# Sample states with blocked queries stationary and two pairs of banks, prompt rows normed between the heads, norm gain in ACT's copy, queries without padding

## The chip, the core and the metric

The kernel runs on one core of a Trainium2 chip. A core has a matrix engine (PE, TensorE, with its weight loads listed as PEld), a vector engine (DVE), a scalar engine (ACT), a general engine (POOL, GpSimd) and a queue that issues transfers (SP), each with an instruction stream of its own; they wait for each other by semaphores. A matrix multiplication holds a stationary operand of up to 128 rows by 128 columns in PE and moves the other through it; the rows are the channels that are summed over. The metric is the device time of one execution in microseconds (us).

## The reference, cut

One step of a decoder layer for a prompt of 512 tokens and 8 sample sequences of 8 tokens each. The stage in question is the gated recurrence (4 heads of 128 by 128 channels) for prompt and samples, and behind it the prompt's block-sparse attention:

```python
def step(s, inp):                        # _hgrn2_scan, one chunk
    qb, fb, kb, vb = inp
    b = jnp.cumsum(fb, axis=2)
    o_inter = jnp.einsum('nhtk,nhkv->nhtv', qb * jnp.exp(b), s)
    ...
    o = o_inter + jnp.einsum('nhts,nhsv->nhtv', attn, vb)
    b_last = b[:, :, -1:, :]
    s_new = (jnp.exp(b_last[:, :, 0, :])[..., None] * s
             + jnp.einsum('nhsk,nhsv->nhkv', kb * jnp.exp(b_last - b), vb))
    return s_new, o

# _hgrn2_branch
o = _rmsnorm(o, gain) * jax.nn.silu(g_raw.reshape(n, t, A_HEADS, A_VDIM))

# _moba_prompt: 8 heads of 64 channels
s_own = jnp.einsum('bhqd,bhkd->bhqk', qf, own_k)       # masked, then softmax with the chosen past block
```

For the samples the state `s` of each of the 8 sequences and 4 heads is read from memory, applied to the queries and written back renewed. `_rmsnorm` divides each row of 128 by its root mean square and multiplies by `gain`, one value a channel. With 512 tokens every past block of the prompt is chosen, so its attention is causal over all keys.

## The kernel before, in words

Every engine's program is written out by hand, and nothing reorders it: the order in the code is the order on the engine, and semaphores say what waits. Tiles are parts of one buffer, `arena`; PE writes into eight banks, `ps[0]` to `ps[7]`.

The recurrence of the prompt runs in 4 tiles of 128 tokens (`PT_` = 4; a fifth tile, 64 rows, holds the samples; `NT` = 5). PE makes the last products of queries and keys (L1046, L1049), turns the decayed keys (L1059, L1060), and then for each prompt tile the state's change (L1067) and the outputs (L1076, L1078), while DVE carries the state along (L1685, L1687). ACT copies the outputs to `oa` (L715) and squares them (L709). Meanwhile POOL multiplies the gate rows `ag` by the norm gain (L522).

Then come the sample states, head by head (L1081 to L1102). PE multiplies the values by the 64 by 64 attention of the samples (L1086), then for each of the 8 sequences its old state, which is stationary, by that sequence's 8 query columns (L1089): the result stands with channels on rows, so ACT copies it (L720) and PE turns it (L1095) before ACT copies it to `oa` (L722). Then PE forms the new states' products in banks 2 and 3 (L1100) from values that DVE has spread over the sequences (`vbd`, L1692). DVE scales the old states (L1697) and adds the products (L1702). POOL stores the new state (L531) and loads the state of the head after next (L535), since two buffers are there; the loads of heads 0 and 1 are issued long before.

When all four heads are done, DVE makes the norm factors with ACT (L1708, L727, L1710) and multiplies the 20 pieces of `oa` (5 tiles, 4 heads) by factor and gate (L1716). PE turns the 20 pieces (L1109), ACT copies them to `oaT` (L731). PE turns 20 pieces of queries and 20 of keys (L1118), and ACT copies each (L740 to L743). The prompt's queries lie in two tiles of 128 rows, `qT` with the even heads on rows 0 to 63 and `qT_odd` with the odd heads on rows 64 to 127, and POOL clears the other 64 rows of each (L541, L543).

The prompt's scores run in 32 steps, 4 query tiles by 8 heads. A step has on PE the scores of one head and query tile (L1130: stationary 128 queries, moving 128 to 512 keys, two instructions), the turns of the probabilities of the step before (L1138, one for each key tile) and the products with the values of two steps before (L1147, two for each key tile). DVE masks (L1727) and finds the maxima (L1729, L1731), ACT makes the exponentials (L750), DVE copies the turned ones (L1738). Query tile 0 has one key tile and query tile 3 has four.

The few lines on which the order rests:

```python
MM(o[:, n * TS:(n + 1) * TS], st0[h % 2][:, n, :], aq[:, h, SEQ + n * TS:SEQ + (n + 1) * TS], ...)   # L1089
pe.wait_ge(so_ev, h + 1)                                                                              # ACT's copy
TR(ps[6 + h % 2][0:NSMP, 0:P], soS[h % 2], ident).then_inc(so2_mm, 1)                                 # L1095
if h:
    pe.wait_ge(sn_r, h)                                                                               # DVE's add
```

Of the kernel before, what the change touches and what calls it, by code (L numbers as in the profile page):

```python
# [17 lines left out]
ALU = mybir.AluOpType  # L18
ACT = mybir.ActivationFunctionType
# [3 lines left out]
P = 128  # L23
# [66 lines left out]
def bass_hybrid_step(nc, x_prompt, x_sample, c_prompt, c_sample, cache_k, cache_v, state_hgrn, page_table,  # L90
# [6 lines left out]
    with ExitStack() as ctx:  # L97
# [40 lines left out]
        vbd = part(arena, SC + 7168, NSEQ, 128)  # L138
# [6 lines left out]
        qT_odd = part(arena, XR + 1024, 4, SEQ)  # L145
# [46 lines left out]
        gainv = part(arena, XR + 4992, 128)  # L192
# [22 lines left out]
        soS = [part(arena, XR + 4864 + 64 * i, 64) for i in range(2)]  # L215
# [8 lines left out]
        def S_(*names):  # L224
            return [sem(n) for n in names]
# [15 lines left out]
        for what, slot in zip(plan, slots):  # L241
# [8 lines left out]
        in_mm, in_ev, zeroed = S_("in_proj_done", "in_proj_copied", "tails_zeroed")  # L250
# [36 lines left out]
        so2_mm, nrm = S_("so_turn_done", "norm_scale")  # L287
# [86 lines left out]
        def rows(t):  # L374
            return P if t < PT_ else NSMP
# [103 lines left out]
        def _(g):  # L479
            g.wait_ge(h_r, KD)  # L480
            g.wait_ge(h_a, KD)
            g.dma_start(gainv, hgrn_norm.to_broadcast([P, P])).then_inc(attn_in, 16)
# [35 lines left out]
            g.wait_ge(in_ev, 16 + 4 * NT)  # L518
            g.wait_ge(attn_in, 16)
# [20 lines left out]
            g.wait_ge(oa_r, 1)  # L540
            g.memset(qT[64:128, :, 0:SEQ], 0.0).then_inc(zeroed, 1)  # L541
            g.drain()
            g.memset(qT_odd[0:64], 0.0).then_inc(zeroed, 1)  # L543
            g.drain()
# [88 lines left out]
        def _(act):  # L633
# [84 lines left out]
            for h in range(AH):  # L718
                act.wait_ge(so_mm, h + 1)
                act.activation(soS[h % 2], ps[4 + h % 2][:, 0:NSMP], ACT.Copy).then_inc(so_ev, 1)  # L720
                act.wait_ge(so2_mm, h + 1)
                act.activation(oa[0:NSMP, PT_, h * P:(h + 1) * P], ps[6 + h % 2][0:NSMP, 0:P], ACT.Copy).then_inc(so_t, 1)  # L722
                act.drain()
                head_squares(NSMP, PT_, (h,))
            act.drain().then_inc(hs_r, 1)
            act.wait_ge(hq_r, 1)
            act.activation(hss[:, :], hss[:, :], ACT.Sqrt).then_inc(hq_r, 1)  # L727
            for t in range(NT):
                act.wait_ge(oat_mm, t + 1)
                r = rows(t)  # L730
                act.activation(oaT[:, :, t * P:t * P + r], ps[t % 2][:, 0:4 * r].rearrange("p (k t) -> p k t", t=r),  # L731
                               ACT.Copy).then_inc(oat_r, 1)
            for u in range(2 * NT):
                x, t = (qT, kT)[u // NT], u % NT
                r = rows(t)
                act.wait_ge(qkt_mm, u + 1)
                cols = slice(t * P, t * P + r)
                src = ps[2 + u % 2][:, 0:4 * r].rearrange("p (k t) -> p k t", t=r)
                if u < PT_:
                    act.activation(qT[0:64, :, cols], src[0:64], ACT.Copy)  # L740
                    act.activation(qT_odd[64:128, :, cols], src[64:128], ACT.Copy).then_inc(qkt_r, 1)
                else:
                    act.activation(x[:, :, cols], src, ACT.Copy).then_inc(qkt_r, 1)  # L743
# [202 lines left out]
        def _(pe):  # L946
# [134 lines left out]
            for h in range(AH):  # L1081
                pe.wait_ge(s0_in2[h % 2], 16 * (h // 2 + 1))
                if h >= 2:
                    pe.wait_ge(so_ev, h - 1)
                o = ps[4 + h % 2]
                MM(o[:, 0:NSMP], ai[0:NSMP, PT_, h * P:(h + 1) * P], attnT[0:NSMP, h, SEQ:T], start=True, stop=False,  # L1086
                   skip_group_check=True)
                for n in range(NSEQ):
                    ins = MM(o[:, n * TS:(n + 1) * TS], st0[h % 2][:, n, :], aq[:, h, SEQ + n * TS:SEQ + (n + 1) * TS],  # L1089
                             start=False, stop=(n == NSEQ - 1), skip_group_check=True)  # L1090
                ins.then_inc(so_mm, 1)
                pe.wait_ge(so_ev, h + 1)
# [10 lines left out]
            pe.wait_ge(oa_r, 1)  # L1103
            for t in range(NT):
                if t >= 2:
                    pe.wait_ge(oat_r, t - 1)
                r = rows(t)
                for k in range(4):
                    ins = TR(ps[t % 2][:, k * r:(k + 1) * r], oa[0:r, t, k * P:(k + 1) * P], ident[0:r, 0:r])  # L1109
                ins.then_inc(oat_mm, 1)  # L1110
            pe.wait_ge(rope_r, 2)
            for u in range(2 * NT):
                x, t = (bq, bk)[u // NT], u % NT
                r = rows(t)
                if u >= 2:
                    pe.wait_ge(qkt_r, u - 1)
                for k in range(4):
                    ins = TR(ps[2 + u % 2][:, k * r:(k + 1) * r], x[0:r, t, k * P:(k + 1) * P], ident[0:r, 0:r])  # L1118
                ins.then_inc(qkt_mm, 1)
            pe.wait_ge(qkt_r, 2 * NT)  # L1120
            pe.wait_ge(oat_r, NT)

            pe.wait_ge(zeroed, 2)
# [27 lines left out]
            pe.wait_ge(attn_in, 32)  # L1151
# [370 lines left out]
        def _(v):  # L1522
# [154 lines left out]
            decayed_keys(AH - 1)  # L1677
            for c in range(PT_):
# [10 lines left out]
            for h in range(AH):  # L1689
                if h:  # L1690
                    v.wait_ge(sn_mm, h)
                TT(vbd[0:NSMP, :, :], ai[0:NSMP, PT_, h * P:(h + 1) * P].unsqueeze(1).to_broadcast([NSMP, NSEQ, P]),  # L1692
                   C["seqmask"][0:NSMP, :].unsqueeze(2).to_broadcast([NSMP, NSEQ, P]), ALU.mult).then_inc(vb_r, 1)
# [6 lines left out]
                for k in range(2):  # L1700
                    x = st1[h % 2][:, 4 * k:4 * k + 4, :]
                    ins = TT(x, x, ps[2 + k][:, :].rearrange("p (n c) -> p n c", c=P), ALU.add)  # L1702
                ins.then_inc(sn_r, 1)

            v.wait_ge(o_ev, PT_)
            v.wait_ge(so_t, AH)
            v.wait_ge(hs_r, 1)
            TSC(hss[:, :], hss[:, :], 1.0 / P, EPS, ALU.mult, ALU.add).then_inc(hq_r, 1)  # L1708
            v.wait_ge(hq_r, 2)
            v.reciprocal(hss[:, :], hss[:, :])  # L1710
            v.drain()
            v.wait_ge(rope_r, 3)
            for t in range(NT):
                for h in range(AH):
                    r, cols = rows(t), slice(h * P, (h + 1) * P)
                    STT(oa[0:r, t, cols], oa[0:r, t, cols], hss[0:r, t * AH + h:t * AH + h + 1], ag[0:r, t, cols],  # L1716
                        ALU.mult, ALU.mult)
            v.drain().then_inc(oa_r, 1)
            v.wait_ge(attn_in, 32)
# [30 lines left out]
            v.wait_ge(qkt_r, 2 * NT)  # L1750
# [494 lines left out]
```

## Time and profile before

| | us |
|---|---|
| median of three runs | 1603.9 (1603.85 to 1604.98) |
| the profiled execution | 1601.64 |
| its span, first to last instruction | 1599.8 |
| PE busy / DVE / ACT / POOL in the span | 1429.8 / 487.2 / 377.4 / 266.5 |
| mean granted clock of PE | 0.944 of full speed |

A granted clock of 1.00 is 2.4 GHz and 0.50 is 1.2 GHz; PE has these two levels. In the profile a floating-point multiplication of this kernel is two matrix instructions on PE, a turn is one. A row of a timeline merges equal instructions that follow each other; the time of a matrix instruction includes its way through PE, so two that follow each other overlap, and the difference of the starts is what one costs in a row of them. The chain of waits names, from the last instruction back, what released each step.

### The profile page before, as it was taken

Reading aid. Unit: us, or ns where it says so; the run is one execution under the profiler, and the core shown is the slowest. Engines: PE = TensorE matmul, PEld = TensorE weight load, DVE = VectorE, ACT = ScalarE, POOL = GpSimd, SP = SyncE. Lnnn points to the kernel's source line nnn. Section 1 sums busy time; section 2 is a strip of 40 time slices with the busy share of each in tenths; the row PEclk is TensorE's granted clock in tenths of the full one; section 3 lists DMA queues with packets and bytes.
Section 4 is the critical chain, followed back from the end, with each engine's and each line's share of the span. In section 5 each row is a group of like instructions: output and inputs, shape, how many; then the busy total and the mean of one; then the engine's idle time right before and its main releaser. Section 6 shows DMA issues by size and latency. Waiting matters only on the chain.

```text
span 1599.8 us, 39297 instructions
## 1 busy us (share of the span) xinstructions
PE 1429.8 (89%) x16284; PEld 932.9 (58%) x16284; DVE 487.2 (30%) x1041; ACT 377.4 (24%) x929; POOL 266.5 (17%) x353
## 2 busy tenths in 40 slices
PE   3899999977878888799999959999999999999980
PEld 2676555565557666667774545555555555555540
DVE  0202575654574342530112261111111111111116
ACT  2211334431434433530001221111111111111113
POOL 0000223632012000001000001222222222222210
PEclk8799999985899999999999978999999999999995
DMA  9775111123019988887100095999999999999934
GB/s 340 249 262 184 53 53 53 53 80 85 7 26 291 307 283 266 260 262 268 45 20 1 27 345 189 367 380 376 354 363 360 380 366 379 378 376 375 365 133 173
DMA packets 188145, 365.37 MB, mean 228 GB/s; under 512 B 13899, under 2 KB 55117, under 8 KB 187478
## 3 DMA queue, kind: packets, MB, share of 16 engines
q1 hardware_dynamic: 174758, 340.05, 59.8%
q0 software_dynamic: 13296, 24.07, 5.2%
q8 instruction: 62, 1.02, 0.3%
q14 instruction: 29, 0.24, 0.0%
HBM read 358.53 MB, written 22.41 MB: 238 GB/s over the span
## 4 chain that ended last, share of the span: by engine, by line
PE 82%; DVE 5%; ACT 3%; DMA 3%; issue 2%; DVEq 2%; SPq 1%; ACTq 1%; POOL 0%; POOLq 0%
PE bank L1469 22%; PE bank L1492 11%; PE bank L1014 9%; PE bank L1007 4%; PE bank L1192 4%; PE bank L1316 4%; PE bank L1358 3%; PE bank L1478 2%; PE bank L1327 2%; PE bank L1196 2%; PE bank L1283 2%; PE bank L1213 2%; PE bank L1046 2%; DMA arena<-in_w_ada_dram 2%; PE bank L1451 1%
## 5 line engine op out<-in xcount | busy, mean ns | idle before, releaser
L1469 PE MATMUL bank<-arena 128*32 128x256 f32 x6336 | 357.7, 382 | 1.4 <-DVE arena L2111 0.8
L1469 PEld LDWEIGHTS bank<-arena 128*32 128x32 f32 x6336 | 204.5, 111 | 138.3 <-issue 10.4
L1492 PE MATMUL bank<-arena 128*32 128x256 f32 x3168 | 184.6, 381 | 0.0
L2120 DVE COPY arena<-bank 128x256 f32<-128x256 f32 x99 | 42.1, 425 | 417.0 <-PE bank L1469 417.0
L597 POOL DMA_INDIRECT y_rows<-arena,cur_s x99 | 98.5, 995 | 279.2 <-issue 144.4
L1014 PE MATMUL bank<-arena 128*128 128x512 f32 x320 | 141.2, 596 | 0.0
L1492 PEld LDWEIGHTS bank<-arena 128*32 128x32 f32 x3168 | 96.3, 110 | 65.8 <-issue 5.5
L899 ACT ACTIVATE arena<-bank 128x128 f32<-128x128 f32 x99 | 27.4, 276 | 351.3 <-PE bank L1478 351.3
L1014 PEld LDWEIGHTS bank<-arena 128*128 128x128 f32 x320 | 59.5, 190 | 68.4 <-issue 67.8
L510 POOL TENSOR_TENSOR arena<-arena 128x512 f32<-128x512 f32 (+1 forms) x28 | 43.7, 1562 | 199.6 <-ACT arena L682 198.2
L1213 PE MATMUL bank<-cst,arena 128*128 128x128 f32 x512 | 63.2, 282 | 13.1 <-DVEq L1757 5.1
L905 ACT ACTIVATE arena<-bank 128x256 f32<-128x256 f32 x99 | 37.9, 383 | 145.0 <-PE bank L1492 145.0
L1213 PEld LDWEIGHTS bank<-cst,arena 128*128 128x128 f32 x512 | 58.1, 145 | 20.6 <-issue 7.1
L1007 PE MATMUL bank<-arena 128*128 128x288 f32 x256 | 66.9, 421 | 1.2 <-DVE arena L1559 0.9
L1192 PE MATMUL bank<-arena 128*128 128x288 f32 x256 | 66.4, 413 | 0.0
L1316 PE MATMUL bank<-arena 128*128 128x288 f32 x256 | 63.5, 407 | 0.4 <-DVEq L1827 0.4
L585 POOL DMA_INDIRECT arena<-h_rows,cur_g x32 | 32.3, 1010 | 168.1 <-issue 168.1
L1007 PEld LDWEIGHTS bank<-arena 128*128 128x128 f32 x256 | 50.2, 199 | 15.4 <-DVE arena L1559 1.1
L672 ACT ACTIVATE arena<-bank 128x512 f32<-128x512 f32 (+1 forms) x36 | 18.5, 514 | 169.2 <-PE bank L1014 94.9
L1192 PEld LDWEIGHTS bank<-arena 128*128 128x128 f32 x256 | 47.4, 190 | 17.1 <-issue 4.9
L1316 PEld LDWEIGHTS bank<-arena 128*128 128x128 f32 x256 | 48.7, 190 | 13.7 <-DVEq L1827 0.5
L1358 PE MATMUL bank<-arena 128*128 128x512 f32 x128 | 55.9, 593 | 0.0
(346 smaller groups left out, 1758.6 us busy)
## 6 DMA issues: line engine op xcount, KB each, us to landing
arena<-in_w_gate_dram SPq DMA_DIRECT2D x33, 2048.0 KB
arena<-in_w_up_dram SPq DMA_DIRECT2D x33, 2048.0 KB, 15.9
arena<-in_w_down_dram SPq DMA_DIRECT2D x33, 2048.0 KB, 16.9
arena<-in_cache_k_dram SPq DMA_DIRECT2D x128, 256.0 KB, 4.0
arena<-in_cache_v_dram SPq DMA_DIRECT2D x128, 256.0 KB, 3.7
arena<-in_w_ada_dram SPq DMA_DIRECT2D x12, 2048.0 KB, 11.3
arena<-in_w_in_dram SPq DMA_DIRECT2D x9, 2048.0 KB, 11.7
out_dram<-arena POOLq DMA_DIRECT2D x8, 512.0 KB, 3.5
```

The costliest lines, as they stand in the source:

```text
L510: g.tensor_tensor(kdec[v % 2][:, 0:cols], af[:, h, 0:cols], diff[v % 2][:, 0:cols], ALU.mult)\
L597: g.indirect_dma_start(out=y_quarters, in_=yj[par][q], in_offset=None, out_offset=bass.IndirectOffsetOnAxis(ap=cur_s[par][:, q:q + 1], axi ...
L905: act.activation(yj[par][q], ps[6 + q % 2][:, 0:256], ACT.Copy).then_inc(yA, 1)
L1007: ins = MM(ps[in_bank[u]][:, 0:T // 2], w[:, k, m * P:(m + 1) * P], hT[:, k, cols], start=(k == 0), stop=(k == KD - 1))
L1014: ins = MM(ps[in_bank[u]][0:rows(v), :], hT[:, k, v * P:v * P + rows(v)], w[:, k, :], start=(k == 0), stop=(k == KD - 1))
L1192: ins = MM(ps[2 * (c % 2)][:, 0:T // 2], ga_w[m % 2][k // 4][:, k % 4, :], hT[:, k, cols], start=(k == 0), stop=(k == KD - 1))
L1213: ins = TR(ps[hp][:, 256 * lo + hi:256 * lo + 256:2], keys[:, n, hp, P * (2 * hi + lo):P * (2 * hi + lo + 1)], ident)
L1316: ins = MM(bank[:, 0:T // 2], w[:, k, (m % 4) * P:(m % 4 + 1) * P], hT[:, k, cols], start=(k == 0), stop=(k == KD - 1))
L1358: ins = MM(ps[banks[u % 3]][:, :], merged[:, k, t * P:t * P + P], w[:, k, :], start=(k == 0), stop=(k == KD - 1))
L1469: ins = MM(ps[2 + q % 2][ROWS * m:ROWS * m + ROWS, 0:256], xgT[par][:, k, ROWS * q:ROWS * q + ROWS], w[:, k, 256 * (m % 2):256 * (m % 2) + ...
L1492: ins = MM(ps[6 + q % 2][ROWS * m:ROWS * m + ROWS, 0:256], hid[q][:, c, ROWS * half:ROWS * half + ROWS], w[:, 2 * half + c, DQ * m:DQ * m ...
L2120: CP(gu[q], ps[2 + q % 2][:, 0:256]).then_inc(gu_ev, 1)
```

## The change

It has four parts.

**Sample states.** The operands of L1089 change places: the queries are stationary, blocked so that for sequence n only its 8 columns of 64 are set (`qbd`, cleared once by DVE and filled for each head by a copy), and the old state moves, 128 columns. The result stands with tokens on rows and all sequences add up in one bank, so the copy `soS` and the turn back leave. `vbd` has two buffers, and the new-state products of odd heads go to banks 0 and 1 instead of 2 and 3. PE waits for DVE's add of two heads before instead of one.

**Prompt rows normed in between.** DVE blocks head 0 while it still carries the prompt's state; the norm of the 16 prompt pieces stands behind head 0's add, that of the sample's four behind head 3's. PE turns the prompt pieces between heads 1 and 2.

**Norm gain.** POOL's multiplication of `ag` and the load of the gain leave; ACT's copy of the turned pieces multiplies by the gain, which then lies on rows.

**Queries unpadded.** `qT_odd` and POOL's clears leave. A head's scores use the 64 rows that hold its channels, of queries and keys alike. The turned keys are copied by DVE instead of ACT, and queries and keys have two banks each.

PE's order in the states of heads 0 and 1, before (waits in brackets are semaphores):

```order
L1086 MATMUL bank4<-arena 128x64 [waits state_in0,state_ready]
L1089 MATMUL bank4<-arena 128x8 x8
L1095 MATMUL bank6<-cst,arena 64x128 [waits so_copied]
L1100 MATMUL bank2<-arena 128x512 [waits v_blocked]
L1100 MATMUL bank3<-arena 128x512
L1086 MATMUL bank5<-arena 128x64 [waits state_in1]
L1089 MATMUL bank5<-arena 128x8 x8
L1095 MATMUL bank7<-cst,arena 64x128 [waits so_copied]
L1100 MATMUL bank2<-arena 128x512 [waits new_state_ready,v_blocked]
L1100 MATMUL bank3<-arena 128x512
```

The same place now, up to the first turns of the prompt rows (L1098 turns; `oa_ready` is DVE's norm):

```order
L1084 MATMUL bank4<-arena 64x128 [waits v_and_q_blocked,state_in0,state_ready]
L1086 MATMUL bank4<-arena 64x128 x8
L1089 MATMUL bank2<-arena 128x512
L1089 MATMUL bank3<-arena 128x512
L1084 MATMUL bank5<-arena 64x128 [waits o_copied,v_and_q_blocked,state_in1]
L1086 MATMUL bank5<-arena 64x128 x8
L1089 MATMUL bank0<-arena 128x512
L1089 MATMUL bank1<-arena 128x512
L1098 MATMUL bank6<-cst,arena 128x128 [waits oa_ready]
```

The turn in each head is gone, and so is the wait for the add of head 0 within head 1; a wait for the prompt's norm has come behind head 1.

DVE's order at the end of the states before (`ebl` holds the decays, `hss` the norm factors):

```order
L1692 TENSOR_TENSOR arena<-arena,cst 64x1024 [waits new_state_product]
L1697 TENSOR_TENSOR arena<-arena,ebl 128x1024 [waits state_out1,state_in1]
L1702 TENSOR_TENSOR arena<-arena,bank2 128x512 [waits new_state_product]
L1702 TENSOR_TENSOR arena<-arena,bank3 128x512
L1708 TENSOR_SCALAR hss<-hss 128x20 [waits o_squares,so_turned_copied,o_copied]
L1710 RECIPROCAL hss<-hss 128x20 [waits o_std]
L1716 SCALAR_TENSOR_TENSOR arena<-arena,hss 128x128 [waits rope_ready]
```

DVE's order now, from head 0's state to the add of head 1:

```order
L1708 TENSOR_TENSOR arena<-arena,ebl 128x1024 [waits state_in0]
L1713 TENSOR_TENSOR arena<-arena,bank2 128x512 [waits new_state_product]
L1713 TENSOR_TENSOR arena<-arena,bank3 128x512
L1719 TENSOR_SCALAR hss<-hss 128x16 [waits o_squares,o_copied]
L1721 RECIPROCAL hss<-hss 128x16 [waits o_std]
L1726 SCALAR_TENSOR_TENSOR arena<-arena,hss 128x128 x16
L1683 TENSOR_TENSOR arena<-arena,cst 64x1024 [waits new_state_product]
L1685 COPY arena<-arena 128x8x8
L1708 TENSOR_TENSOR arena<-arena,ebl 128x1024 [waits state_in1]
L1713 TENSOR_TENSOR arena<-arena,bank0 128x512 [waits new_state_product]
L1713 TENSOR_TENSOR arena<-arena,bank1 128x512
```

The norm of the prompt rows has moved from behind the last head to between the adds of heads 0 and 1, with the blocking of head 2 behind it.

The diff, cut:

```diff
+        vbd = [part(arena, SC + 7168, NSEQ, 128), part(arena, QF + 2304 + 1152, NSEQ, 128)]
+        qbd = [part(arena, QF + 2304 + 576 * i, NSEQ, 72) for i in range(2)]
+        qbd64 = [part(arena, QF + 2304 + 576 * i, NSEQ, NSMP) for i in range(2)]
...
@@ gpsimd
-            for r, t0, t1 in ((P, 0, PT_), (NSMP, PT_, NT)):
-                o = ag[0:r, t0:t1, :].rearrange("p t (h c) -> p (t h) c", c=P)
-                g.tensor_tensor(o, o, gainv[0:r, :].unsqueeze(1).to_broadcast([r, (t1 - t0) * AH, P]), ALU.mult)
-            g.drain().then_inc(rope_r, 1)
...
-            g.memset(qT[64:128, :, 0:SEQ], 0.0).then_inc(zeroed, 1)
...
-            g.memset(qT_odd[0:64], 0.0).then_inc(zeroed, 1)
...
@@ scalar
+            def take_oa(t):
+                act.wait_ge(oat_mm, t + 1)
...
+                act.activation(oaT[:, :, t * P:t * P + r], ps[6 + t % 2][:, 0:4 * r].rearrange("p (k t) -> p k t", t=r),
+                               ACT.Copy, scale=colv[:, 72:73]).then_inc(oat_r, 1)
+
+            sample_rows(0)
+            sample_rows(1)
+            for t in range(PT_):
+                take_oa(t)
+            sample_rows(2)
+            sample_rows(3)
...
@@ tensor
+            def sample_state(h):
+
                 pe.wait_ge(s0_in2[h % 2], 16 * (h // 2 + 1))
...
+                o = ps[4 + h % 2][0:NSMP, 0:P]
+                MM(o, attnT[0:NSMP, h, SEQ:T], ai[0:NSMP, PT_, h * P:(h + 1) * P], start=True, stop=False)
+                for n in range(NSEQ):
+                    ins = MM(o, qbd64[h % 2][:, n, :], st0[h % 2][:, n, :], start=False, stop=(n == NSEQ - 1))
+                ins.then_inc(so_mm, 1)
                 for k in range(2):
-                    ins = MM(ps[2 + k][:, :], kdT[0:NSMP, h, PT_, :], vbd[0:NSMP, 4 * k:4 * k + 4, :].rearrange("p n v -> p (n v)"),
+                    ins = MM(ps[2 - 2 * (h % 2) + k][:, :], kdT[0:NSMP, h, PT_, :], vbd[h % 2][0:NSMP, 4 * k:4 * k + 4, :].rearrange("p n v -> p (n v)"),
                              start=True, stop=True)
                 ins.then_inc(sn_mm, 1)
...
+            sample_state(0)
+            sample_state(1)
+            pe.wait_ge(oa_r, 1)
+            for t in range(PT_):
+                turn_oa(t)
+            sample_state(2)
+            sample_state(3)
+            pe.wait_ge(oa_r, 2)
+            turn_oa(PT_)
...
-                    MM(ps[s_ % 2][:, 0:(i + 1) * P], (qT, qT_odd)[h % 2][:, h // 2, i * P:(i + 1) * P],
-                       kT[:, h // 2, 0:(i + 1) * P], start=True, stop=True).then_inc(sc_mm, 1)
+                    rr = slice(64 * (h % 2), 64 * (h % 2) + 64)
+                    MM(ps[s_ % 2][:, 0:(i + 1) * P], qT[rr, h // 2, i * P:(i + 1) * P],
+                       kT[rr, h // 2, 0:(i + 1) * P], start=True, stop=True).then_inc(sc_mm, 1)
@@ vector
+            v.wait_ge(kt_mm, AH)
+            v.memset(arena[:, QF + 2304:QF + 2304 + 1152], 0.0)
...
+            block(1)
+            new_state(0)
             v.wait_ge(o_ev, PT_)
+            head_rows(range(PT_), 1)
+            block(2)
+            new_state(1)
+            block(3)
+            new_state(2)
+            new_state(3)
             v.wait_ge(so_t, AH)
...
+            head_rows((PT_,), 2)
             for t in range(NT):
...
+                r = rows(t)
+                v.wait_ge(qkt_mm, 2 * t + 2)
+                CP(kT[:, :, t * P:t * P + r], ps[t % 2][:, 0:4 * r].rearrange("p (k t) -> p k t", t=r)).then_inc(kT_r, 1)
```

`block(h)` is the spread of the values (the former L1692) and the copy of 64 query columns into `qbd`; `new_state(h)` is the former L1697 to L1702; `head_rows` is the former L1708 to L1716 for the tiles that it is given.

## Rows read from the trace of the kernel before

**Rows 1.** Stretches: bounds, length, each engine's busy us (count), PEclk, DMA share, GB/s.

```profile
345.00:356.00 11.00, 9.55 (x77) 8.98 (x76) 3.00 (x12) 7.17 (x28) 0.00 (x0) 0.96 0.00 0
359.50:396.00 36.50, 28.18 (x74) 17.30 (x73) 17.40 (x36) 4.86 (x17) 6.06 (x7) 0.50 0.34 93
396.30:400.30 4.00, 4.00 (x19) 3.30 (x20) 0.00 (x0) 1.98 (x4) 3.09 (x2) 0.50 0.00 0
400.50:409.70 9.20, 5.61 (x42) 4.03 (x40) 0.00 (x0) 8.20 (x16) 0.86 (x2) 1.00 0.09 26
414.10:427.60 13.50, 12.91 (x49) 9.74 (x48) 9.55 (x35) 3.98 (x16) 0.00 (x0) 0.50 0.00 1
427.80:472.00 44.20, 39.75 (x244) 27.98 (x243) 34.04 (x89) 14.41 (x42) 0.00 (x0) 1.00 0.00 1
```

**Rows 2.** Chain of waits from the first sample state to the first score: start, us, what.

```profile
356.72 0.43 PE bank L1086 x2
...
371.93 0.69 PE bank L1086 x2
...
396.31 4.31 PE bank L1109 x20
...
409.76 0.50 PE bank L1130 x2
```

**Rows 3.** Timeline around POOL's gain product: start, us, engine, line, operation, operands, idle before.

```profile
328.77 5.85 POOL L522 TENSOR_TENSOR arena<-arena 128x2048 f32<-128x2048 f32 x2 [0.31 <-issue]
328.94 4.54 DVE L1633 TENSOR_TENSOR arena<-arena 64x64 f32<-64x64 f32 x1
332.09 0.33 PE L1049 MATMUL bank<-arena 128*64 128x64 f32 x2
333.60 0.69 DVE L1627 TENSOR_TENSOR arena<-bank,arena 128x512 f32<-128x512 f32 x1
```

**Rows 4.** Timeline of PE and DVE, 345 to 391 us; rows*columns of a stationary operand.

```profile
345.82 1.06 PE L1067 MATMUL bank<-arena 128*128 128x128 f32 x8
...
363.47 1.29 DVE L1702 TENSOR_TENSOR arena<-arena,bank 128x512 f32<-128x512 f32 x2 [4.36 <-PE bank L1100]
364.68 1.21 DVE L1692 TENSOR_TENSOR arena<-arena,cst 64x1024 f32<-64x1024 f32 x1
...
367.93 3.78 PE L1100 MATMUL bank<-arena 64*128 64x512 f32 x4
...
390.08 0.17 DVE L1708 TENSOR_SCALAR hss<-hss 128x20 f32<-128x20 f32 x1
...
390.89 5.33 DVE L1716 SCALAR_TENSOR_TENSOR arena<-arena,hss 128x128 f32<-128x128 f32 x20
```

**Rows 5.** Timeline of PE in the scores: starts of tiles 1 to 3, steps within.

```profile
420.00 1.17 PE L1130 MATMUL bank<-arena 128*128 128x256 f32 x2
...
423.71 1.17 PE L1130 MATMUL bank<-arena 128*128 128x256 f32 x2
424.67 0.64 PE L1138 MATMUL bank<-cst,arena 128*128 128x128 f32 x2
425.10 0.95 PE L1147 MATMUL bank<-arena 128*128 128x64 f32 x4
425.85 1.17 PE L1130 MATMUL bank<-arena 128*128 128x256 f32 x2
...
434.00 0.86 PE L1130 MATMUL bank<-arena 128*128 128x384 f32 x2
...
449.72 1.08 PE L1130 MATMUL bank<-arena 128*128 128x512 f32 x2
...
467.04 0.66 PE L1138 MATMUL bank<-cst,arena 128*128 128x128 f32 x4
```

**Rows 6.** Timeline of PE in the first norm's turns: 128-row turns and one of 64.

```profile
45.94 0.37 PE L990 MATMUL bank<-cst,arena 64*128 64x64 f32 x1
...
47.28 0.37 PE L990 MATMUL bank<-cst,arena 64*128 64x64 f32 x1
```

More of the change, by code:

```diff
@@ L214, in bass_hybrid_step @@
         pages = sb("pages", 128, I32)
-        soS = [part(arena, XR + 4864 + 64 * i, 64) for i in range(2)]
         jobs_v = part(arena, BQ + 2304, NP).bitcast(I32)
@@ L717, in _, with sample_rows @@
                 head_squares(P, c, range(AH))
-            for h in range(AH):
+            act.drain().then_inc(hs_r, 1)
+            act.wait_ge(hq_r, 1)
+            act.activation(hss[:, 0:PT_ * AH], hss[:, 0:PT_ * AH], ACT.Sqrt).then_inc(hq_r, 1)
+            def sample_rows(h):
                 act.wait_ge(so_mm, h + 1)
-                act.activation(soS[h % 2], ps[4 + h % 2][:, 0:NSMP], ACT.Copy).then_inc(so_ev, 1)
-                act.wait_ge(so2_mm, h + 1)
-                act.activation(oa[0:NSMP, PT_, h * P:(h + 1) * P], ps[6 + h % 2][0:NSMP, 0:P], ACT.Copy).then_inc(so_t, 1)
+                act.activation(oa[0:NSMP, PT_, h * P:(h + 1) * P], ps[4 + h % 2][0:NSMP, 0:P], ACT.Copy).then_inc(so_t, 1)
@@ new lines, in _ @@
+            sample_rows(0)
[4 more added lines that the diff above has]
+            sample_rows(3)
+            act.drain().then_inc(hs_r, 1)
+            act.wait_ge(hq_r, 3)
+            act.activation(hss[:, PT_ * AH:], hss[:, PT_ * AH:], ACT.Sqrt).then_inc(hq_r, 1)
+            take_oa(PT_)
+            for t in range(NT):
+                r = rows(t)
+                act.wait_ge(qkt_mm, 2 * t + 1)
+                act.activation(qT[:, :, t * P:t * P + r], ps[2 + t % 2][:, 0:4 * r].rearrange("p (k t) -> p k t", t=r),
+                               ACT.Copy).then_inc(qkt_r, 1)
@@ L1150, in _ @@
             pe.wait_ge(ob_r, PT_)
-            pe.wait_ge(attn_in, 32)
+            pe.wait_ge(attn_in, 16)
             for t in range(PT_):
@@ L1688, in _, with new_state @@
                 v.drain().then_inc(s_up, 1)
[L1689 to L1693, printed above, removed]
+                if c == 0:
+                    block(0)
+            def new_state(h):
                 v.wait_ge(s0_in2[h % 2], 16 * (h // 2 + 1))
@@ L1701, in _, with head_rows @@
                     x = st1[h % 2][:, 4 * k:4 * k + 4, :]
-                    ins = TT(x, x, ps[2 + k][:, :].rearrange("p (n c) -> p n c", c=P), ALU.add)
+                    ins = TT(x, x, ps[2 - 2 * (h % 2) + k][:, :].rearrange("p (n c) -> p n c", c=P), ALU.add)
                 ins.then_inc(sn_r, 1)
-            v.wait_ge(o_ev, PT_)
-            v.wait_ge(so_t, AH)
[L1707 to L1712, printed above, removed]
-            for t in range(NT):
[L1714 to L1719, printed above, removed]
+            def head_rows(tiles, step):
+                cols = slice(AH * tiles[0], AH * (tiles[-1] + 1))
+                v.wait_ge(hs_r, step)
+                TSC(hss[:, cols], hss[:, cols], 1.0 / P, EPS, ALU.mult, ALU.add).then_inc(hq_r, 1)
+                v.wait_ge(hq_r, 2 * step)
+                v.reciprocal(hss[:, cols], hss[:, cols])
+                v.drain()
+                for t in tiles:
+                    for h in range(AH):
+                        r, cols = rows(t), slice(h * P, (h + 1) * P)
+                        STT(oa[0:r, t, cols], oa[0:r, t, cols], hss[0:r, t * AH + h:t * AH + h + 1], ag[0:r, t, cols],
+                            ALU.mult, ALU.mult)
+                v.drain().then_inc(oa_r, 1)
+            v.wait_ge(in_ev, 16 + 4 * NT)
+            block(1)
+            new_state(0)
+            v.wait_ge(o_ev, PT_)
+            head_rows(range(PT_), 1)
[4 more added lines that the diff above has]
+            new_state(3)
+            v.wait_ge(so_t, AH)
+            head_rows((PT_,), 2)
+            for t in range(NT):
+                r = rows(t)
+                v.wait_ge(qkt_mm, 2 * t + 2)
+                CP(kT[:, :, t * P:t * P + r], ps[t % 2][:, 0:4 * r].rearrange("p (k t) -> p k t", t=r)).then_inc(kT_r, 1)
+            v.wait_ge(attn_in, 16)
             NU = PT_ * BH
@@ L1748, in _ @@
                     v.drain()
-            v.wait_ge(qkt_r, 2 * NT)
+            v.wait_ge(qkt_r, NT)
+            v.drain()
             v.memset(arena[:, BQ:BQ + 2048], 0.0)
```

86 lines of the change are left out of this document (29 added, 57 removed).

## The prediction

> **What bounds the kernel now.** I read the stretch table with the granted clock first [rows 1], then the chain of work [rows 2], then the timeline of each engine between 326 and 472 us, since every edit lies there. From 356.7 us, where PE begins the first sample state, to 409.76 us, where the first prompt score starts, the chain is serial: per head PE applies the old state (L1086, L1089), ACT copies, PE turns (L1095), PE forms the new state (L1100), then DVE adds, POOL stores and loads head 2's or 3's state; afterwards DVE norms all rows, PE turns them, then turns queries and keys [rows 2]. The clock of PE was 1.2 GHz from 359.5 to 400 us although PE was busy for 28 of the first 36.5 us, and 2.4 GHz after 4 us of turns without a gap [rows 1]. In the scores it was 1.2 GHz from 414 us, in query tile 0, to 427.6 us, in the middle of tile 1, and 2.4 GHz for the rest of tile 1 and for tiles 2 and 3 [rows 1].
>
> **The gain product leaves POOL.** It takes 5.85 us, and DVE's little add of 64 by 64 beside it takes 4.54 us [rows 3]. That is not on the path in full: PE is still on its last product, to 332.09 + 0.33 = 332.4 us, and DVE takes that product at 333.60 us [rows 3]. So 1.1 us at most, and part of it goes since PE then works at 1.2 GHz until about 345.8 us whenever it starts (0.96 in the mean of the 11 us from 345, so the lower level for their first 0.9) [rows 1]. I take 0.5, ends 0 and 1.1. The scale in ACT's copy is the same copy with an operand: nothing. DVE's new clearing of 1152 columns lies between its last keys and the first state product, where it waits for PE; blocking head 0 (1.21 us [rows 4] and a copy) lies under PE's prompt outputs. POOL's two clears and ACT's split copies go.
>
> **Sample states, prompt norm between.** Head 0 starts at 356.2. Its price: 16 instructions of 128 columns against 128 rows cost 2.0 at 2.4 GHz, by 8 in 1.06 [rows 4]; the new-state products took 3.78 at 1.2 GHz [rows 4], so 1.9 at 2.4; the first pair 0.3. Together 4.2, and 7.8 at 1.2 GHz (16 at 0.21, by 19 turns in 4.00 us [rows 1], 3.78, 0.5). The copy and the turn back, some 0.9 a head, leave. The new instructions use all 128 rows, so I let heads 0 and 1 keep 2.4 GHz: done at 360.4 and 364.6.
> DVE adds head 0 (1.29 [rows 4]) until 361.7, then norms the prompt rows. Before, factors and 20 products took 390.08 to 396.3 us, 6.2 [rows 2, 4]; 16 take 4 x 0.27 less, 5.1: 366.8. Queued behind that on DVE are blocking head 2 (1.21 and 0.25) and head 1's state (1.21 and 1.29): 370.9. PE, which waits for the norm from 364.6, turns the 16 prompt pieces at 1.2 GHz in 3.4: 370.2. Head 2 is then done by 374.4 or 378.0 at either level. Head 3 cannot start: its load is issued after head 1's add, and before, that took from 363.47 + 1.29 = 364.8 to 371.9 us, 7.2 [rows 2, 4]: 378.1. PE has idled, so 7.8: 385.9. Add 1.3, the norm of the sample rows 6.2 - 16 x 0.27 = 1.9: 389.1.
> Then 44 turns. Before, queries and keys took 9.2 us at 2.4 GHz, with ACT busy 8.2 of them [rows 1]; with four banks and DVE on the keys PE sets the pace: at 1.2 GHz for 4 us, as the turns before them did, then at 2.4 for 2.2, and 0.5 for the last copy: first score at 395.8 in place of 409.76. **This part gains 14.0.** With everything at 2.4 GHz it would be 19; with everything at 1.2 GHz, 7.
>
> **Queries unpadded.** L1130 has the same count and the same columns, but only 64 of 128 rows. Rows of PE with 64 rows: L1100, back to back for 3.78 us in each of four heads [rows 4], is most of what PE did in the stretch from 359.5 us, and the clock never rose there; turns with 128 rows had it back after 4 us, and the padded scores got it back in tile 1 [rows 1]. So I price the unpadded scores by the stretch that they resemble, the one with 64 rows, though only L1130, 0.96 of a step of 2.14 us in tile 1 [rows 5], has 64 rows here. Tile 0 does less on PE than before, so the drop at its middle stays; what is lost is the return. **Scores at 1.2 GHz throughout:** a step of tile 1 is 0.96 + 0.43 + 0.75 = 2.14 with PE never idle [rows 5]; columns make it 3.2 in tile 2 and 4.27 in tile 3. The first two steps of a tile still turn the tile before, so eight steps are 16.2, 24.5 and 33.1, together 73.8, against 14.0, 15.7 and 17.3 between the tile starts of rows 5, 47.0: +26.8, and 0.4 in what follows.
> Besides, each step now goes from 128 rows to 64 and back. The one place where PE did that without waiting: four turns and one of 64 rows every 1.34 us [rows 6], where 4 x 0.21 + 0.11 would be 0.95; so 0.38 for there and back at 1.2 GHz. PE has no idle time to hide it in 24 steps: +9.1 (ends 0 and 12). The Trainium skill says the same in TensorEngine Tiling (Array Packing), Key Properties: a change of tiling mode drains TensorE; without that rule and row the sum would be 9.1 less. **Scores +36.3.**
>
> **Sum.** 1601.6 (the profiled execution, span 1599.8) - 14.0 + 36.3 = 1623.9. The median lies 2.3 above the profiled time, so 1626.2. Nothing behind gives time back: the stages after the scores follow PE, and the values' loads wait for the last prompt output. By the ends of the costs: 1603.9 + 27.2 - 19 = 1612 and 1603.9 + 39.2 - 7 = 1636.
>
> **Rivals.** *The clock returns in tile 1 as before*, since PE is busy all the same. For it: PE is without a gap in tile 1 at 1.2 GHz. Against: the 36 us of L1100 and its like. Then the 14.0 stand and only the changes of rows cost, hidden under waits for ACT except in tile 3, some 2: 1592. The Trainium skill has it so: TensorE: Matmul & The Clock Gate, What's actually happening, ties the clock to how busy PE has recently been and nowhere to rows; by that rule this rival holds. The trace speaks against it, with PE busy 28.2 of 36.5 us at 0.50 [rows 1].
> *The clock returns late.* Between the two; the change breaks even when it returns some 22 steps into the 32, near the end of tile 2 (tile 1 loses 5, tile 2 12): 1595 to 1620.
> *The state part doesn't overlap as written*: the load of head 3 and DVE's queue eat all the gain, and the scores are slow: 1640. Against: the turn back and the waits for ACT do leave.
>
> **How the numbers follow.** Slow scores 0.80, clock back in tile 1 0.13, late 0.05, no overlap 0.02. Faster by over 0.2% (about what a measurement tells from no change) is the second and a third of the third, 0.15; within 0.2% 0.02; slower 0.83. The range takes the first with its ends and the slow part of the third: 1606 to 1635.
>
> **What would show it.** Right: first score near 396 us; granted clock 0.50 from tile 0's middle to the last score; eight steps of tile 3 in some 33 us where they took 17.3 [rows 5]; PE idle before head 3 until its load lands; no DVE add of 4.5 us. Wrong: a clock of 1.00 in tiles 2 and 3, or a score stage no longer than before.

## The result, and the profile after

The changed kernel takes 1624.1 us in the median, the kernel before 1603.9: a ratio of 1.012 (95% interval 1.010 to 1.014), slower by 20.3 us where 22.3 were forecast. The profiled execution of the changed kernel took 1619.3 us with a span of 1617.4; the four executions lie between 1619.3 and 1627.9, so it is the shortest of them.

By marks on PE, the two profiled executions differ like this (before: 332.35 first turned key, 356.72 and 409.76 as in [rows 2]):

| stretch | before, us | after, us | difference | forecast |
|---|---|---|---|---|
| start to PE's first turned keys | 332.35 | 326.80 | -5.6 | 0 |
| to the first sample state | 24.4 | 22.9 | -1.5 | -0.5 |
| to the first prompt score | 53.0 | 38.9 | -14.1 | -13.5 |
| to the first turn of the outputs | 63.1 | 99.3 | +36.2 | +36.3 |
| to the end of the span | 1127.0 | 1129.5 | +2.5 | 0 |

The first and the last row are not put down to the change. The first turned keys start at 330.3 to 332.4 us in the other traces below, of kernels with and without the edits ahead of that point, and the last stretch, the same code in all, takes 1126.4 to 1132.7 us. Without these two the difference is +20.6, which is that of the medians.

The same stretches in the windows of the kernel after (columns as in [rows 1]): states, the first 4.4 us of the scores, the rest of the scores, and what follows up to the sample keys.

```profile
349.69:388.63 38.94, 28.64 (x148) 20.76 (x149) 22.78 (x47) 11.52 (x32) 6.62 (x8) 0.82 0.34 94
388.63:393.02 4.39, 2.15 (x12) 1.40 (x12) 2.83 (x12) 2.27 (x7) 0.00 (x0) 1.00 0.00 2
393.02:487.90 94.88, 93.64 (x292) 63.30 (x293) 44.78 (x124) 18.41 (x59) 0.00 (x0) 0.50 0.00 1
487.90:495.33 7.43, 3.77 (x16) 3.00 (x17) 6.51 (x17) 2.39 (x4) 7.19 (x9) 0.72 0.73 147
```

The third row is the loss: PE is busy for 93.64 of 94.88 us, and the granted clock is 0.50 (1.2 GHz) throughout, where before it was back at 427.7 us for the rest of the scores [rows 1].

PE in the states and the first scores of the kernel after (timeline, columns as in [rows 4]):

```profile
350.05 1.96 PE L1086 MATMUL bank<-arena 128*64 128x128 f32 x16
351.94 1.98 PE L1089 MATMUL bank<-arena 64*128 64x512 f32 x4
...
360.32 1.09 PE L1098 MATMUL bank<-cst,arena 128*128 128x128 f32 x8 [2.23 <-DVEq L1728]
...
371.17 0.69 PE L1084 MATMUL bank<-arena 64*64 64x128 f32 x2 [4.02 <-DMA arena<-in_state_hgrn_dram]
371.78 3.67 PE L1086 MATMUL bank<-arena 128*64 128x128 f32 x16
375.39 2.25 PE L1089 MATMUL bank<-arena 64*128 64x512 f32 x4
...
381.40 6.67 PE L1118 MATMUL bank<-cst,arena 128*128 128x128 f32 x40
388.63 0.49 PE L1131 MATMUL bank<-arena 64*128 64x128 f32 x4 [0.56 <-ACT arena L734]
```

Heads 0 to 2 run at 2.4 GHz (the 16 instructions with the state in 1.96 us each), and head 3 waits 4.02 us for its load and then starts at 1.2 GHz (3.67 us), as the prediction had it. The prompt turns were put at 1.2 GHz and ran at 2.4 (8 in 1.09 us), and head 3 was put at 1.2 GHz to its end, but its last products are mostly at 2.4 again (2.25 us).

A step of query tile 1 and one of tile 3 of the kernel after, with the starts of tiles 2 and 3 and the turn behind the last score:

```profile
406.36 1.22 PE L1131 MATMUL bank<-arena 64*128 64x256 f32 x2
407.51 0.69 PE L1139 MATMUL bank<-cst,arena 128*128 128x128 f32 x2
407.99 0.95 PE L1148 MATMUL bank<-arena 128*128 128x64 f32 x4
408.88 1.22 PE L1131 MATMUL bank<-arena 64*128 64x256 f32 x2
...
418.93 1.65 PE L1131 MATMUL bank<-arena 64*128 64x384 f32 x2
...
446.50 2.07 PE L1131 MATMUL bank<-arena 64*128 64x512 f32 x2
...
464.02 2.07 PE L1131 MATMUL bank<-arena 64*128 64x512 f32 x2
...
468.67 2.07 PE L1131 MATMUL bank<-arena 64*128 64x512 f32 x2
...
479.96 1.11 PE L1139 MATMUL bank<-cst,arena 128*128 128x128 f32 x4
```

A step of tile 1 takes 408.88 - 406.36 = 2.52 us where the padded one took 2.14 at the same clock [rows 5], and a step of tile 3 takes 468.67 - 464.02 = 4.65 where the forecast by columns was 4.27: 0.38 more in both, the price taken for the two changes of row mode from [rows 6].

### The profile page after: what moved, and what is told of

It reads as the page before. It is cut to its first block, busy times and chain, and to the rows that moved or that the text cites. A ratio compares the mean times of both kernels' runs of the same rounds, so it can differ in the third digit from the quotient of the medians.

```text
span 1617.4 us, 39286 instructions
## 1 busy us (share of the span) xinstructions
PE 1457.4 (90%) x16280; PEld 951.2 (59%) x16280; DVE 487.4 (30%) x1053; ACT 372.6 (23%) x917; POOL 256.5 (16%) x348
## 4 chain that ended last, share of the span: by engine, by line
PE 84%; DVE 5%; DMA 3%; ACT 3%; issue 2%; DVEq 1%; SPq 1%; ACTq 1%; POOL 0%; POOLq 0%
PE bank L1470 22%; PE bank L1493 11%; PE bank L1006 9%; PE bank L1193 4%; PE bank L999 4%; PE bank L1317 4%; PE bank L1359 3%; PE bank L1131 2%; PE bank L1479 2%; PE bank L1328 2%; PE bank L1197 2%; PE bank L1284 2%; PE bank L1038 2%; PE bank L1148 2%; PE bank L1214 2%
## 5 line engine op out<-in xcount | busy, mean ns | idle before, releaser
L891 ACT ACTIVATE arena<-bank 128x128 f32<-128x128 f32 x99 | 27.3, 276 | 351.0 <-PE bank L1479 351.0
L1317 PEld LDWEIGHTS bank<-arena 128*128 128x128 f32 x256 | 48.7, 190 | 13.7 <-DVEq L1855 0.5
```

Source lines behind the costliest of these rows:

```text
L1317: ins = MM(bank[:, 0:T // 2], w[:, k, (m % 4) * P:(m % 4 + 1) * P], hT[:, k, cols], start=(k == 0), stop=(k == KD - 1))
```

## The experiments

The theory: once PE has fallen to 1.2 GHz in query tile 0, scores with 64 rows keep it from getting 2.4 GHz back. Its rivals: the clock goes by how busy PE is and the loss comes from the new start of the scores; or it is the changes between row modes, not the rows. "Stretch" below is from the first score to the first turn of the outputs.

**Padding back in the changed kernel, and only the padding taken out of the kernel before.** In a_padded the changed kernel has its two padded query tiles again:

```diff
-                    MM(ps[s_ % 2][:, 0:(i + 1) * P], qT[rr, h // 2, i * P:(i + 1) * P], kT[rr, ...
+                    MM(ps[s_ % 2][:, 0:(i + 1) * P], (qT, qT_odd)[h % 2][:, h // 2, i * P:(i + 1) * P], kT[:, ...
```

> The changed kernel with the two padded query tiles and POOL's clears back; everything else as changed. Theory A (the 64 rows of the scores keep PE at 1.2 GHz once it has fallen there): the stretch from the first score to the first turn of the outputs is some 63 us as before, where it was 99.3 after the change, granted clock 1.00 from the middle of query tile 1 on; 1624 - 36 = 1588 us. Theory B (the clock stays low because the scores now start from another state: two turns' worth of waiting less ahead of them): still about 99 us and 1624 us.

Measured: 1587.0 us, a ratio to before of 0.990 (0.988 to 0.993); the stretch is 64.5 us. b_unpadded is the kernel before with the edit turned round (`[rr]` for `[:]`):

> The kernel before with one edit: the scores use the 64 rows of their head; the padded tiles are still made. Theory A: granted clock 0.50 from tile 0 to the last score, the stretch of the scores 99 us in place of 63.1, and 1604 + 36 = 1640 us. Theory B: the clock comes back in tile 1 as before; only the changes between 128 and 64 rows cost, 0 to 9 us: 1604 to 1613 us.

Measured: 1641.0 us, 1.024 (1.022 to 1.027); the stretch is 99.5 us. The windows of the two, a_padded up to the return of the clock and behind it, then b_unpadded:

```profile
395.40:405.50 10.10, 9.60 (x35) 7.25 (x35) 6.77 (x28) 3.09 (x13) 0.00 (x0) 0.50 0.00 1
405.60:455.40 49.80, 42.45 (x263) 30.19 (x262) 38.30 (x101) 15.69 (x48) 0.00 (x0) 1.00 0.00 1
```

```profile
412.90:509.60 96.70, 95.22 (x298) 64.41 (x297) 46.05 (x130) 18.92 (x61) 0.00 (x0) 0.50 0.00 1
```

The loss comes with the 64-row scores alone, whatever state they start from; whether by the rows or by the changes of row mode that come with them is the next question. The rest of the change is worth 1604 - 1587 = 17 us.

**Rows or changes of row mode?** b_rows65 multiplies 65 rows in every score of the kernel before, so that no row mode changes:

```diff
-                    MM(..., (qT, qT_odd)[h % 2][:, h // 2, i * P:(i + 1) * P], kT[:, h // 2, 0:(i + 1) * P], ...
+                    rr = (slice(0, 65), slice(0, 65))[h % 2]
+                    MM(..., (qT, qT_odd)[h % 2][rr, h // 2, i * P:(i + 1) * P], kT[rr, h // 2, 0:(i + 1) * P], ...
```

This run, b_switch, b_dummy128, b_dense and b_unpad23 are one execution each. Measured: 1633.1 us, stretch 90.4 us, both a little over what was expected. Its window, and two steps of tile 1 at 1.2 GHz:

```profile
411.10:499.00 87.90, 85.74 (x299) 65.53 (x297) 46.25 (x130) 19.20 (x62) 0.00 (x0) 0.50 0.00 1
```

```profile
427.44 1.17 PE L1131 MATMUL bank<-arena 65*128 65x256 f32 x2
...
429.57 1.17 PE L1131 MATMUL bank<-arena 65*128 65x256 f32 x2
```

A step takes 429.57 - 427.44 = 2.13 us, that of the padded scores (2.14), so the price of changing row mode isn't in it, and the clock still never came back. So fewer rows by themselves are enough. One thing besides the rows differs: the odd heads multiply 64 rows of zeros and a single channel. That zeros in PE hold the clock down is not likely, since the second half of b_dense below, whose stationary operand has one value a row that is not zero, got 2.4 GHz back, but no run separates it in the scores. The other half is b_switch, where a product of 64 rows and one column follows each padded score, and its control b_dummy128 with 128 rows:

```diff
+                    MM(ps[7][:, 0:1], qT[0:64, h // 2, i * P:(i + 1) * P], kT[0:64, h // 2, 0:1], start=True, stop=True)
```

> The kernel before, padded, with one product of 64 rows and a single column added behind each score (32 in all, into an unused bank; its result is not used). If the rows count (theory A): the clock comes back near the middle of tile 1 as before, and the stretch grows by the changes alone, at most 32 times 0.38: 63 to 75 us. If it is the changes between row modes that keep the clock down: 0.50 to the end, and a step of tile 3 near 4.7 us as after the change.

> The control of b_switch: the kernel before with the same one-column product behind each score, but of 128 rows, so that the row mode never changes (its result is not used). If the changes of row mode are what held the clock down in b_switch (back at 485 us, in tile 3, where before it was back at 427.7): back in tile 1 here, the stretch of the scores 63 to 67 us, 1604 to 1608 us. If the added product with its load of weights does it: 0.50 into tile 3 here too, the stretch 85 to 94 us, 1626 to 1635 us.

Measured: b_switch 1635.2 us, stretch 94.0 us, the clock back at 485.0 us in tile 3; b_dummy128 1607.2 us, stretch 69.0 us (63 to 67 were expected), back at 440.0 us, in the first step of tile 2. The windows at the lower level and behind it, of b_switch and of b_dummy128:

```profile
413.40:484.90 71.50, 71.50 (x241) 52.02 (x240) 34.48 (x101) 14.19 (x48) 0.00 (x0) 0.50 0.00 1
485.00:503.20 18.20, 17.72 (x115) 13.38 (x114) 11.42 (x25) 4.67 (x12) 0.00 (x0) 1.00 0.00 0
```

```profile
412.71:440.00 27.29, 27.04 (x115) 25.21 (x115) 16.20 (x57) 7.26 (x28) 0.00 (x0) 0.50 0.00 1
440.10:477.60 37.50, 35.38 (x241) 28.79 (x239) 28.21 (x69) 11.59 (x32) 0.00 (x0) 1.00 0.00 1
```

Here the expectation of my theory was wrong: with all rows in the scores the changes of mode alone put the return off by 44 us against the control (71.5 us at 0.50 and 27.3), and the small product in the control puts it off by 13.7 us (27.3 us at 0.50 where before had 13.65). It isn't rows against changes: each of them by itself keeps the clock down for longer, and in the changed kernel both are there. Only with the long steps of tile 3 did the clock return in b_switch; in the changed kernel, with the scores at half the rows, it did not.

**Rows in a stream without gaps.** b_dense puts 12 products of 64 rows and 512 columns, then 12 of 128 rows, into the wait ahead of the turns:

```diff
+            pe.wait_ge(so_t, AH)
+            pe.wait_ge(rope_r, 2)
+            for x in (64, 128):
+                for k in range(12):
+                    MM(ps[7][:, :], ident[0:x, :], bq[0:x, k % PT_, :], start=True, stop=True)
             pe.wait_ge(oa_r, 1)
```

> The kernel before with 24 products of 512 columns added in the wait ahead of the turns of the normed rows, where the clock is at 0.50: first 12 with 64 rows, then 12 with 128, one behind the other, results unused. If rows count: the 12 with 64 rows run at 1.2 GHz from first to last (1.89 us each, 22.7 us), and the clock rises a few us into those with 128. If only being busy counts: it rises a few us into the first 12. Time of the whole: 20 to 30 us over before, not of interest.

The windows of the 12 with 64 rows, of the first 4.4 us with 128, and of the rest:

```profile
386.63:407.20 20.57, 20.57 (x25) 7.68 (x23) 6.98 (x24) 0.22 (x1) 5.79 (x5) 0.50 0.17 49
407.20:411.60 4.40, 4.40 (x6) 1.85 (x6) 0.00 (x0) 0.00 (x0) 0.00 (x0) 0.50 0.02 4
411.70:420.00 8.30, 8.30 (x22) 3.71 (x21) 0.00 (x0) 0.00 (x0) 0.00 (x0) 1.00 0.00 0
```

PE streams 64 rows without a gap for 20.6 us at 1.2 GHz, each product taking 1.71 us and not the 1.89 of the expectation, and has 2.4 GHz from 411.7 us, in the stream with 128 rows that begins at 407.2. The Trainium skill (TensorE: Matmul & The Clock Gate, What's actually happening) has the clock set by how busy PE has recently been; the first of these rows, busy for all of its 20.57 us at 0.50, speaks against that as long as busy means having work.

**Do 64 rows pull the clock down as well?** b_unpad23 uses 64 rows in tiles 2 and 3 of the kernel before only; a_reversed runs the changed kernel's tiles in the order 3 to 0.

```diff
+                    rr = slice(64 * (h % 2), 64 * (h % 2) + 64) if i >= 2 else slice(0, 128)
```

> The kernel before with scores on 64 rows in query tiles 2 and 3 alone; tiles 0 and 1 are padded, so the clock should be back in the middle of tile 1. If 64 rows only hinder the return (weak form): 1.00 to the last score, tiles 2 and 3 take 33.0 us and at most 16 times 0.2 more, 1604 to 1608 us. If 64 rows among other work pull the clock down (strong form): 0.50 within tile 2, the two tiles some 60 us, 1630 us.

> The changed kernel, unpadded, with the query tiles in the order 3, 2, 1, 0. Theory A in its strong form (work with 64 rows among other work pulls the clock down from 2.4 GHz too): 1.2 GHz after a few us of tile 3, stretch of the scores near 99 us, 1624 us. Theory A in its weak form (64 rows only keep it from rising again, and it falls in tile 0 for its idle half): the long tiles come first, right behind the dense turns, and keep 2.4 GHz; steps of tile 3 at 2.2 to 2.5 us, the stretch 57 to 68 us, 1582 to 1593 us.

Measured: b_unpad23 1607.6 us, stretch 64.8 us, clock 1.00 from 426 us to the last score:

```profile
426.00:472.90 46.90, 42.92 (x247) 28.98 (x245) 35.09 (x90) 14.43 (x42) 0.00 (x0) 1.00 0.00 1
```

The weak form holds: in these two tiles 64 rows don't pull it down from 2.4 GHz, and the changes of mode cost 1.7 us in the whole stretch. a_reversed gave 1621.9 us (1.012, 1.010 to 1.015) and a stretch of 99.3 us, the number of the strong form, but not by its mechanism. Its first scores and what follows:

```profile
390.59 1.13 PE L1131 MATMUL bank<-arena 64*128 64x512 f32 x4 [0.56 <-ACT arena L734]
393.98 0.66 PE L1139 MATMUL bank<-cst,arena 128*128 128x128 f32 x4 [2.26 <-ACTq L744]
394.56 1.91 PE L1131 MATMUL bank<-arena 64*128 64x512 f32 x2
```

With tile 3 first as with tile 0 first, PE has to wait for the first probabilities (2.26 us here), the clock fell at 394.8 us right behind that wait, and with 64 rows it never came back. My expectation had overlooked that wait. That the wait and not the 64 rows brought the clock down is argued from a_padded, where it fell in the same place with 128 rows (at 395.3 us, behind a wait of 2.92 us); no padded run has the tiles in this order.

**The state part.** b_gain takes POOL's product out of the kernel before and puts the gain in ACT's copy:

```diff
-                g.tensor_tensor(o, o, gainv[0:r, :].unsqueeze(1).to_broadcast([r, (t1 - t0) * AH, P]), ALU.mult)
...
-                               ACT.Copy).then_inc(oat_r, 1)
+                               ACT.Copy, scale=colv[:, 72:73]).then_inc(oat_r, 1)
```

> The kernel before with POOL's multiplication by the norm gain taken out and the gain in ACT's copy as in the change, nothing else. My step: DVE's small add falls from 4.54 to 0.2 us; from PE's first turned keys to the first sample state 24.4 us become 23.9 (23.3 to 24.4), 1603 us. Rival, from the changed kernel's trace (22.9 us there): the product cost 1.5 us and more, and 22.9 is reached with this edit alone.

Measured: 1598.4 us in one execution (before on the same chip: 1608.6 in one), 23.2 us from the first turned keys to the first state. DVE in the last head (the small addition is the last row):

```profile
330.41 0.69 DVE L1620 TENSOR_TENSOR arena<-bank,arena 128x512 f32<-128x512 f32 x1 [3.31 <-PE bank L1042]
...
331.92 0.21 DVE L1626 TENSOR_TENSOR arena<-arena 64x64 f32<-64x64 f32 x1
```

DVE takes PE's last product (end 330.38) at 330.41 where it came 1.2 us late before [rows 3]. Seven traces without POOL's product show 22.9 to 23.3 us for this part, seven with it 24.1 to 25.6 (before is 24.4): without the product it is 0.8 to 2.7 us shorter, 1.8 between the means. The rival's 1.5 was nearer than my 0.5.

a_pad_late is a_padded with the norm and the turns of the prompt rows behind head 3; a_pad_early has head 1's new state ahead of the norm and the turns behind head 2:

```diff
             new_state(0)
+            new_state(1)
+            block(2)
             v.wait_ge(o_ev, PT_)
             head_rows(range(PT_), 1)
-            block(2)
-            new_state(1)
```

> a_padded with the norm and the turns of the prompt rows put behind head 3, the sample states otherwise as changed. If the norm in between hides 5.1 us of DVE and 3 us of turns under the states: from the first sample state to the first score 43 to 44 us, where a_padded took 36.0. If it mostly pays for itself, because in between it holds up head 1's add and with it the load of head 3: that load is issued some 4 us earlier and the stretch is 36 to 39 us. 1587 to 1595 us in all.

> a_padded with head 1's new state ahead of the prompt norm on DVE, and the turns of the prompt rows behind head 2 on PE. If head 3's load (issued behind head 1's add, 4.0 us of PE's waiting in the changed kernel) ends last: head 3 starts 3 to 5 us earlier, the stretch from first state to first score is 32 to 33 us in place of 36.0, 1583 us. If DVE's queue ends last anyway: the norm now delays the turns by the same time, 36 us, 1587 us.

Measured from first state to first score: a_padded 36.0 us, a_pad_late 42.5 (1591.2 us in one execution), a_pad_early 36.6 (1586.5 us; 0.989, 0.987 to 0.991, not to be told from a_padded). PE in a_pad_late, then in a_pad_early:

```profile
368.01 0.68 PE L1095 MATMUL bank<-arena 64*64 64x128 f32 x2 [4.31 <-DMA arena<-in_state_hgrn_dram]
...
384.58 3.86 PE L1109 MATMUL bank<-cst,arena 128*128 128x128 f32 x16 [6.39 <-DVEq L1739]
...
390.76 0.46 PE L1109 MATMUL bank<-cst,arena 64*128 64x64 f32 x4 [2.32 <-DVEq L1739]
```

```profile
367.44 0.68 PE L1095 MATMUL bank<-arena 64*64 64x128 f32 x2 [4.25 <-DMA arena<-in_state_hgrn_dram]
...
383.37 0.69 PE L1109 MATMUL bank<-cst,arena 64*128 64x64 f32 x4 [3.14 <-DVEq L1739]
```

The norm in between is worth 6.5 us: put last, PE waits 6.39 us for it (the 2.32 us behind are for the norm of the sample rows). An earlier load of head 3 is worth nothing: the same wait of some 4 us then stands ahead of head 2, whose load the turns of the prompt rows had covered. In that order head 3 waits for no load any more, and the end comes no earlier.

**A version that uses the 64 rows.** a_paired issues the scores of an even and an odd head one behind the other, into four banks:

```diff
+                if s_ < NU and s_ % 2 == 0:
...
+                    if s_ >= 4:
+                        pe.wait_ge(ex_r, s_ - 2)
+                    for h in (s_ % BH, s_ % BH + 1):
...
+                        MM(sb_[h % 4][:, 0:(i + 1) * P], qT[rr, ...], kT[rr, ...], ...).then_inc(sc_mm, 1)
```

> The changed kernel, unpadded, with the scores of an even and the next odd head issued one behind the other into four banks (two more than now), so that a pair can run side by side on the two halves of the rows, as the first two scores of the changed kernel did (4 instructions of 128 columns in 0.49 us, as 2 take). If pairs run side by side but the clock stays low: the stretch of the scores is 99.3 less half of the scores' columns (17 us at 1.2 GHz) and half of the changes of row mode (6 us), 76 us, 1601 us. If two halves at once count like 128 rows: the clock is back in tile 1 and the stretch is 55 to 62 us, 1580 to 1587 us. If pairs don't run side by side: 93 us, 1618 us.

Measured: 1596.6 us, 0.996 (0.994 to 0.998), between 1592 and 1608; stretch 74.0 us in the profiled one. Two pairs, at 1.2 and at 2.4 GHz, and the windows on both sides of the clock's return:

```profile
435.02 1.65 PE L1134 MATMUL bank<-arena 64*128 64x384 f32 x4
...
446.02 1.13 PE L1134 MATMUL bank<-arena 64*128 64x512 f32 x4
```

```profile
394.60:442.30 47.70, 43.16 (x169) 31.59 (x169) 27.97 (x88) 12.41 (x44) 0.00 (x0) 0.50 0.00 1
442.40:464.40 22.00, 17.07 (x125) 13.55 (x123) 16.16 (x37) 6.23 (x16) 0.00 (x0) 1.00 0.00 1
```

Pairs run side by side (four instructions of 384 columns in the 1.65 us in which the changed kernel ran two), and the clock is back, but only in tile 3, between the two outcomes that I had written down for pairs. It beats the kernel before by 7 us and loses to a_padded by 10.

## Why the prediction was right

- **The clock in the scores** was the step that decided, and it held: 0.50 from 393.0 us, in tile 0, to the end of the scores. The evidence for it was thin: the stretch at 0.50 [rows 1] had gaps in it, L1100's 64 rows were only four times 3.78 us, 15 of its 28 busy us [rows 4], and most of the rest was L1089 in heads 1 to 3, with all 128 rows and 8 columns:

```profile
363.69 3.58 PE L1089 MATMUL bank<-arena 128*128 128x8 f32 x16
```

  What the prediction lacked came afterwards: b_dense shows 64 rows at 0.50 without gaps, and b_rows65 shows fewer rows at 0.50 in the scores. The rival by how busy PE is, 1592 us, needed the clock back in tile 1; that happened in a_padded and not in the changed kernel.
- **The sum of the scores**, +36.3 against +36.2, is so close by luck: its errors cancel. Tiles 1 to 3 take 479.96 - 399.88 = 80.1 us, 33.1 over the 47.0 of before, where 26.8 + 9.1 = 35.9 were put: the eight steps by columns were counted full, though the last step of tile 3 ends behind the mark. That comes back where 0.4 were put: 487.90 - 479.96 = 7.9 us behind it, against 472.84 - 467.04 = 5.8 before; and tile 0 took 11.25 us where it took 10.24, which I had left at nothing.
- **The changes of row mode**: 0.38 a step, as forecast from [rows 6]. The Trainium skill (TensorEngine Tiling (Array Packing), Key Properties) says that a change of tiling mode drains TensorE; the 2.52 and 4.65 us agree with it. What I missed is that they also put the clock's return off by themselves (b_switch); in the sum they appeared only with their length.
- **The states**: first state to first score 38.9 against 39.6 forecast (395.8 - 356.2). Heads 0 and 1 kept 2.4 GHz, head 3 waited for its load, as written. Behind that two errors cancel: head 3 took 6.5 us and not 7.8, as the clock came back within it, and from the sample turns to the first score it was 7.9 us (from 380.78) and not 6.7, as the turns spent 5.4 us and not 4 at 1.2 GHz. a_padded and a_reversed show 36.0 and 36.5, so the term of this part is 14 to 17 us. By a_pad_late 6.5 of it are the norm in between; the rest is left for the stationary queries, the banks and the quicker turns, which no run takes apart.
- **The gain product** was the term with the wrong size: 0.5, with ends 0 and 1.1, against 0.8 to 2.7. I had let part of DVE's 1.1 us vanish in a fixed return of the clock near 345.8 us, and the return is not fixed. The stretch at the lower level behind the first turned keys, in b_gain, in b_unpad23 (which keeps the product) and before:

```profile
335.80:342.60 6.80, 5.89 (x26) 5.43 (x27) 0.89 (x4) 2.08 (x6) 1.86 (x2) 0.50 0.77 227
```

```profile
337.20:344.00 6.80, 5.37 (x24) 4.91 (x25) 1.35 (x5) 2.60 (x8) 1.86 (x2) 0.50 0.77 224
```

```profile
335.55:345.75 10.20, 5.86 (x26) 5.40 (x27) 3.40 (x12) 3.58 (x9) 1.86 (x2) 0.50 0.80 235
```

  It lasts 6.8 us in all seven traces without the product; with it 6.8 in two (b_unpad23 and b_dense, 24.1 us) and 10.2 in five (24.4 to 25.6). Where the clock returns alike, the product costs 0.8 to 1.2 us, about DVE's 1.1; the rest is the later return, and why that comes in five traces and not in the other two stays open.

## What to carry to other kernels

Zeros that fill PE's rows aren't waste as long as the clock hangs on them: the same scores with 64 of 128 rows issued as many columns, cost 0.38 us a step for the changes of row mode, and kept PE at 1.2 GHz for 95 us, so the unpadding lost 37 us (1624 - 1587) and ate the 17 that the rest of the change had gained. A busy PE in the profile says nothing of that; before you narrow a product, read the granted clock beside the rows of the stationary operand, and look for the wait behind which the clock falls. If rows are halved, issue the two halves back to back, so that they run side by side; the kernel to keep here is the changed one with padded queries.

## What the hardware showed that was not expected

- 64 rows back to back for 20.6 us stayed at 1.2 GHz, and the same stream with 128 rows came to 2.4 GHz (b_dense). Rows that hold zeros count: the padded scores multiply 64 rows of zeros.
- Scores of two heads on the two halves of the rows ran at the same time without being asked to: 4 instructions of 128 columns in 0.49 us at the start of the scores of the changed kernel, where 2 take 0.48.
- One product of a single column in each step, of full rows, put the clock's return off from 13.65 to 27.3 us behind its fall (b_dummy128, one execution; seven other traces with padded scores there show 10 to 14 us). What the clock goes by exactly, these runs don't settle.
